# Gate weights cast into SBUF in one step, and three neighbouring transfers re-ordered, in a two-layer encoder trunk

**Trace summary.** One profiled execution on the slowest core, in us unless ns is written; L12 is line 12 of the kernel. 1 busy time (PEld: TensorE's weight loads), 2 busy tenths in 40 slices (PEclk: granted clock), 3 DMA queues, 4 the chain that ended last, 5 costly groups with the idle time before them and its releaser, 6 DMA issues.

```text
span 3285.2 us, 58532 instructions; the slowest of 8 cores (3271.9 to 3285.2 us)
## 1 busy us (share of the span) xinstructions
PE 3179.1 (97%) x18974; PEld 1463.9 (45%) x19216; DVE 2103.2 (64%) x3367; ACT 1406.8 (43%) x2164; POOL 685.4 (21%) x774
## 2 busy tenths in 40 slices
PE   7999996999999999999999999999999999999998
PEld 3444442444444444444444444444444444444443
DVE  4778782648557476484566666678566475575665
ACT  4556541324333243242676777763233242242331
POOL 5665602021120220211000000000220220211202
PEclk9999998999999999999999999999999999999999
DMA  8888889798898897784555454459556455564561
GB/s 146 167 168 193 164 225 213 196 255 213 187 243 208 230 233 212 214 220 147 190 172 161 161 173 164 162 171 274 190 177 201 143 196 164 170 215 134 171 211 62
DMA packets 210503, 615.48 MB, mean 187 GB/s; under 512 B 112192, under 2 KB 112448, under 8 KB 167872
## 3 DMA queue, kind: packets, MB, share of 16 engines
q1 hardware_dynamic: 203040, 544.43, 52.2%
q0 software_dynamic: 7168, 67.29, 15.3%
HBM read 561.50 MB, written 141.56 MB: 214 GB/s over the span
## 4 chain that ended last, share of the span: by engine, by line
PE 89%; DVE 2%; issue 2%; SPq 2%; DMA 2%; ACT 1%; POOL 0%; another core or an unknown queue 0%; DVEq 0%; POOLq 0%; ACTq 0%
PE psb L325 38%; PE psb L491 17%; PE psb L510 13%; PE psb L333 9%; PE psb L647 2%; PE psb L469 1%; PE psb L605 1%; PE psb L610 1%; PE psb L633 1%; PE psb L479 1%; DMA R<-res 1%; PE psb L424 1%; PE psb L639 1%; PE psb L377 1%; SPq L1402 1%
## 5 line engine op out<-in xcount | busy, mean ns | idle before, releaser
L325 PE MATMUL psb<-xb,ring 128*128 128x512 bf16 x6246 | 1376.3, 380 | 10.7 <-DMA ring<-wsrc 3.1
L325 PEld LDWEIGHTS psb<-xb,ring 128*128 128x128 bf16 x6368 | 623.3, 98 | 758.7 <-issue 10.7
L793 ACT ACTIVATE cb<-psb,zero,vec 128x512 f32<-128x512 f32 x352 | 272.9, 775 | 857.9 <-PE psb L325 855.4
L491 PE MATMUL psb<-ring,gbuf 128*128 128x512 bf16 x2587 | 569.3, 379 | 7.1 <-DVE ple L1069 4.3
L491 PEld LDWEIGHTS psb<-ring,gbuf 128*128 128x128 bf16 x2640 | 258.0, 98 | 317.1 <-issue 6.5
L899 DVE TENSOR_TENSOR R<-R,psb 128x512 f32<-128x512 f32 x128 | 83.2, 679 | 461.5 <-PE psb L491 414.3
L854 ACT ACTIVATE Pt<-psb,zero 128x1024 bf16<-128x1024 f32 (+3 forms) x312 | 329.1, 1076 | 101.8 <-PE psb L610 99.4
L785 ACT ACTIVATE ge<-cb,vec 128x512 f32<-128x512 f32 x352 | 253.3, 720 | 228.8 <-DVE cb L1007 228.7
L1252 POOL TENSOR_TENSOR rs<-mv,epst 128x1 f32<-128x1 f32 x128 | 37.5, 293 | 1496.7 <-DVE mv L907 1496.7
L1283 POOL TENSOR_TENSOR R<-R,alpha_t 128x1024 f32<-128x1024 f32 x64 | 149.3, 2355 | 753.2 <-DMA R<-res 753.1
L1004 DVE SCALAR_TENSOR_TENSOR cb<-psb,vec,cb 128x511 f32<-128x511 f32 x352 | 263.7, 749 | 48.4 <-ACT gh L797 15.2
(11 more groups left out here) (121 smaller groups left out, 3057.4 us busy)
## 6 DMA issues: line engine op xcount, KB each, us to landing
ring<-wc SPq DMA_DIRECT2D x304, 1024.0 KB, 6.9
res<-R SPq DMA_DIRECT2D x96, 512.0 KB, 8.6
R<-res SPq DMA_DIRECT2D x96, 512.0 KB, 10.6
wc<-wsrc POOLq DMA_DIRECT2D x46, 1024.0 KB, 15.7
zrow<-zn SPq DMA_DIRECT2D x96, 256.0 KB, 9.2
ring<-wc SPq DMA_DIRECT2D x32, 768.0 KB, 17.1
X<-xN SPq DMA_DIRECT2D x32, 512.0 KB, 13.2
out<-R SPq DMA_DIRECT2D x31, 512.0 KB, 3.0
```

The source lines that it names most:

```text
L325: i = pe.matmul(ps[b], lhsT=w[:, kc * 512 + col:kc * 512 + col + 128], rhs=src[:, kc, :], start=kc == 0, stop=kc == 7)
L491: i = pe.matmul(ps[bs[tb]], lhsT=gbuf[:, j, tb * 128:tb * 128 + 128], rhs=slot(L)[:, j8 * 512:j8 * 512 + 512], start=j == 0, stop=j == NFF ...
L793: act.activation(out=cb[j % 3][:, :], in_=ps[b], func=AF.Identity, bias=zero[:, :], scale=vcol(dw, 2 * NFF + j)).then_inc(*c_act.up((s, t, ...
```

**Old kernel.**

- Median of the runs: 3285.43 us
- Profiled execution, its time: 3286.77 us
- Its span in the profile, slowest of 8 cores: 3285.2 us (cores from 3271.9)
- TensorE matmul (PE) busy: 3179.1 us, 97%
- VectorE (DVE) busy: 2103.2 us, 64%
- ScalarE (ACT) busy: 1406.8 us, 43%
- GpSimd (POOL) busy: 685.4 us, 21%
- SyncE's DMA queue: 544.43 MB, 52.2% of the 16 DMA engines
- GpSimd's DMA queue: 67.29 MB, 15.3% of the 16 DMA engines
- Chain that ended last: PE 89%; DVE, DMA, SyncE's queue and issue 2% each

**Task.**

```python
def reference(x, p, ...):
    for i in range(2):                       # layer 0: pooling + conv mixer, layer 1: chunked attention
        mix = pool_conv_mixer(...) if i == 0 else chunked_rel_attention(...)
        x = layer_norm(DEEPNORM_ALPHA * x + mix, ln_mix_g[i], ln_mix_b[i])
        gate_, val = jnp.split(x @ ffn_w_up[i], 2, axis=-1)            # 1024 -> 2 x 2816
        ffn = (gelu(causal_dwconv(gate_, ...)) * val) @ ffn_w_down[i]  # 2816 -> 1024
        gate = jax.nn.sigmoid(x @ ple_w_gate[i] + ple_b_gate[i])       # the gate weights, 1024 x 1024
        ple = gate * (p[i] @ ple_w_proj[i])                            # 256 -> 1024
        x = layer_norm(DEEPNORM_ALPHA * x + ffn + ple, ln_ffn_g[i], ln_ffn_b[i])
    return x
```

**Change tried.** The gate weights `wg` and the projection `wp` of pass B no longer go by way of the bf16 copy: GpSimd's queue reads their f32 source and writes bf16 straight into SBUF. The six DN blocks of layer 0 are converted within pass A (17 conversions there instead of 16), none in B's first tile, and the rest of the list is spread over tiles 1 to 7. The transposed load of B's second tile moves behind the loads of R. Pass D is unchanged.

```diff
@@ -244,6 +244,8 @@
         lgb_land = C("lgb_land")
         wg_land = C("wg_land")
         wp_land = C("wp_land")
+        wg_cast = C("wg_cast")
+        wp_cast = C("wp_cast")
         bg_land = C("bg_land")
         pb_cast = [C("pb_cast%d" % i) for i in range(2)]
         out_land = [C("out_land%d" % i) for i in range(4)]
@@ -288,10 +290,9 @@
             return dn_pe.at(key[1:]) if key[0] == "dn" else B.filled(key)
 
 
-        to_convert = (list(range(W_B, W_B + DN)) + [W_B + WG, W_B + WG + 1, NBLK] + list(range(W_B + DN, W_B + WG))
-                      + list(range(W_K, W_D + DN)) + [W_D + WG, W_D + WG + 1, NBLK + 1] + list(range(W_D + DN, W_D + WG)))
+        to_convert = (list(range(W_B, W_B + WG)) + list(range(W_K, W_D + DN)) + [W_D + WG, W_D + WG + 1, NBLK + 1] + list(range(W_D + DN, W_D + WG)))
         conv_index = {blk: i for i, blk in enumerate(to_convert)}
-        EARLY = 16
+        EARLY = 17
 
         def converted(blk):
             i = conv_index[blk]
@@ -458,7 +459,7 @@
                                 token_group(("C", NT - 1, "z", tb, h), R8, ao[1], tb, slot(L))
                             release(L, ("C", NT - 1, "z", 3, h))
                 if t == 0:
-                    pe.wait_ge(*wg_land.at(s))
+                    pe.wait_ge(*(wg_cast if s == "B" else wg_land).at(s))
                     pe.wait_ge(*wp_dve.at(s))
                 pe.wait_ge(*pb_cast[t % 2].at((s, t)))
                 for tb in range(4):
@@ -1045,7 +1046,7 @@
                         z_step("C", NT - 1, 2 * (j - 10))
                         z_step("C", NT - 1, 2 * (j - 10) + 1)
                     if t == 0 and j == 20:
-                        dve.wait_ge(*wp_land.at(s))
+                        dve.wait_ge(*(wp_cast if s == "B" else wp_land).at(s))
                         dve.tensor_scalar(out=wp[:, :, :], in0=wp[:, :, :], scalar1=0.5, scalar2=None, op0=ALU.mult).then_inc(*wp_dve.up(s))
                         dve.wait_ge(*bg_land.at(s))
                 product(NFF - 1)
@@ -1282,20 +1283,32 @@
                 pool.wait_ge(*r_land[tb].at((s, t)))
                 pool.tensor_tensor(out=R[tb][:, :], in0=R[tb][:, :], in1=alpha_t[:, :], op=ALU.mult).then_inc(*ra_pool.up((s, t, tb)))
 
+            def cast_proj():
+                pool.wait_ge(*mix_pool.at((NT - 1, 3, "d")))
+                pool.dma_start(out=wp[:, :, :], in_=wpp[0:128, :].rearrange("p (k n) -> p k n", k=2)).then_inc(*wp_cast.up("B", 16))
+
+            def cast_gate():
+                pool.wait_ge(*B.emptied(("A", NT - 1, "z", 3, 1)))
+                for h in range(2):
+                    blk = W_B + WG + h
+                    pool.dma_start(out=wg[:, h, :], in_=wsrc[blk * 128:(blk + 1) * 128, :]).then_inc(
+                        *wg_cast.up(("B", h) if h == 0 else "B", 16))
+
+            def later(t):
+                return EARLY + (2 + 26 * (t - 1) // (NT - 2) if t else 0)
+
             def ffn(s, t):
 
-                lo = (EARLY if t == 0 else 20 + 28 * (t - 1) // (NT - 1)) if s == "B" else 0
-                hi = 20 + 28 * t // (NT - 1) if s == "B" else 0
+                lo, hi = (later(t - 1), later(t)) if s == "B" and t else (0, 0)
                 cut = [lo + (hi - lo) * k // 4 for k in range(5)]
                 if t:
                     convert(cut[0], cut[1])
                     roots(s, t - 1)
                     convert(cut[1], cut[2])
                 elif s == "B":
+                    cast_proj()
                     roots("A", NT - 1)
-                    for i in range(lo, hi):
-                        pool.wait_ge(*B.filled((s, t, "v", 11 + 2 * (i - lo))))
-                        convert(i, i + 1)
+                    cast_gate()
                 if t:
                     convert(cut[2], cut[3])
 
@@ -1431,11 +1444,11 @@
             def load_gate(s):
                 l = LAYER[s]
                 w = FFN_OF[s] + WG
+                sp.dma_start(out=bg[:, :], in_=rows[8 + l, :].partition_broadcast(128)).then_inc(*bg_land.up(s, 16))
+                if s == "B":
+                    return
                 sp.wait_ge(*converted(NBLK + l))
                 sp.dma_start(out=wp[:, :, :], in_=wcp[l * 128:(l + 1) * 128, :].rearrange("p (k n) -> p k n", k=2)).then_inc(*wp_land.up(s, 16))
-                sp.dma_start(out=bg[:, :], in_=rows[8 + l, :].partition_broadcast(128)).then_inc(*bg_land.up(s, 16))
-                if s == "B":
-                    sp.wait_ge(*B.emptied(("A", NT - 1, "z", 3, 1)))
                 for h in range(2):
                     sp.wait_ge(*converted(w + h))
                     sp.dma_start(out=wg[:, h, :], in_=wc[(w + h) * 128:(w + h + 1) * 128, :]).then_inc(*wg_land.up((s, h) if h == 0 else s, 16))
@@ -1460,7 +1473,6 @@
                 if t == NT - 1:
                     for i in range(1, 4):
                         ring_load(W_B + UP + i)
-                    load_xb("B", 1)
                 load_x(t)
                 for tb in range(4):
                     store_r("A", t - 1, tb)
@@ -1482,6 +1494,7 @@
                     ring_load(W_B + DN + 2)
                     load_r("B", 0, 2)
                     load_r("B", 0, 3)
+                    load_xb("B", 1)
                     load_scales("B")
                     for i in range(3, 6):
                         ring_load(W_B + DN + i)
```

**Outcome.** The edit saved 1.0% of the run time.

The changed kernel takes 3249.16, 3250.85 and 3253.27 us, against 3282.14 to 3286.03 us before: the ratio is 0.9896, with a 95% interval of 0.9882 to 0.991, some 34 us less.

What follows compares the result with a forecast made beforehand. The prediction took TensorE, busy for 97% of the span, to bound the kernel. Its terms summed to 19.6 + 3 + 5 - 2 = 26 us won, giving 3259 us, with a range of 3246 to 3280 us.

Steps and rivals of the forecast that it cites:

- TensorE bounds the kernel: Whole kernel: TensorE is busy for 97% of the span, so only idle time at the seam can be won.
- the gain at the seam: Seam between passes A and B: 26 us won, expected to stay because TensorE is the bound from there to the end.
- the 19.63 us wait for the gate weights `wg`: First gate product at the seam: the whole wait of 19.63 us counted as won, with the weights issued near 475 us.
- about 3 us of low clock: Gate products behind the first wait at the seam: about 3 us at the lower clock counted as won.
- `wg` profits from the removed conversions and from a queue of its own: Seam: four conversions gone and an own queue for `wg`; even twice a conversion's 18.0 us lands it at 511 us.
- the wait for `ple`: Fourth gate group at the seam: 9.57 us hanging on R's loads, of which half, 5 us, counted as won.
- the transposed load of the second tile and more conversion in pass A: SyncE's queue held some 11 us ahead of three DN blocks, plus slightly more conversion in pass A: about 2 us lost.
- The strongest way to the other side: Seam: f32 loads land as late as before, transposed load delays DN blocks 11 us, nothing won: 3296 us; slower given 0.09.
- the R term: Seam: R's loads move forward but TensorE asks 20 us sooner, so half of 9.57 us, 5 us, counted as won.

**Why the prediction was right on the time, and which step failed.**

The main cause of the 34 us is that four weight conversions (f32 to bf16, DRAM to DRAM) no longer run at the seam between the mixer pass and the first FFN tile. They took 36 us of all 16 DMA engines there, and what TensorE needed next came late beside them. The kernel before with these four left out, and nothing else of the change, takes 3250 to 3255 us, as the changed kernel does (3249 to 3253). The changed kernel with four extra conversions at the old place, for which nothing waits at the seam, takes 3285.27 us, the time of before.

- That TensorE bounds the kernel and that the gain at the seam would stay to the end: right. From the first down-projection to the end the eight cores take 2717.9 us before and 2718.1 us after in the mean.
- That the 19.63 us wait for the gate weights `wg` would go, with about 3 us of low clock: right. On core 6 they are issued at 460.61 us, 14 us earlier than forecast, and land in 12.2 and 21.1 us, the later one some 30 us ahead of its use. The first two groups of gate products take 4.32 us where they took 7.05 us behind the wait, 2.7 us less.
- That `wg` profits from the removed conversions and from a queue of its own, named side by side: either alone brings the weights in time, but only the first brings the gain. With the old route and no conversions at the seam, the weights landed in a median of 15.9 us, TensorE didn't wait for them, and the whole gain was there. With the new route and four conversions put back, the weights, issued ahead of them at 455 us, were in time as well (16.2 us), but the kernel took 3279.66 and 3282.00 us: the wait had only moved, to 24.13 us for an up-projection block on SyncE's queue. The Trainium skill ("DMA: Bandwidth & Descriptors", Issuing engines are not separate DMA queues) says that transfers run on the same 16 engines whichever engine started them; this pair of runs agrees.
- That the wait for `ple` (the gated product that is added to the residual rows R), which hangs on the loads of R, would be only halved, 5 us: this is the step that failed. R's loads moved forward by 33 us (532.60 to 499.51 us), because the row stores ahead of them landed in 26.9 us instead of 61.7, while TensorE asked for them only 17 us sooner. So its two waits, 9.57 and 2.27 us, went altogether, and with them some 2.6 us of low clock that was not counted: 14.4 us instead of 5. The same cause, the conversions, stood behind the waits for `wg` and for R, and I let it cure one whole and the other by half. (The longer wait fell in the seventh of the eight groups, not in the fourth as the prediction has it; no term changes by that.)
- That the transposed load of the second tile and more conversion in pass A would cost 2 us: the up-projection ended 1.5 us later in the mean of the cores, 2.6 us on core 6. The 11 us counted for the transposed load were those of another tile's; in its new place it held SyncE's queue for 15.62 us, and the down-projection still ran through without a wait. With this load put back the kernel took 3250.45 to 3251.73 us, so these runs can't tell its cost from nothing; the fuller pass A was not tried by itself.

On core 6 the terms came to 19.6 + 2.7 + 14.4 - 2.6 = 34 us, where 19.6 + 3 + 5 - 2 = 26 us had been forecast: the time of 3250.85 us lies inside the range, 5 us from its lower end, though the R term was about a third of what was won there. The strongest way to the other side, f32 loads landing as late as before, did not happen.

**What to carry to other kernels.**

When several loads come late in one stretch, add up what each DMA queue takes of the 16 engines there, and look for the transfer that nothing in that stretch needs so soon. Here one microsecond of engine time taken by DRAM-to-DRAM work cost about one microsecond of the slowest core: 36 us of conversions for 34 us before, and, added to the changed kernel, 20.5 for 19.4 us (1 MB copies), 35.6 for 34.4 us (conversions) and 46.9 for 48.0 and 51.8 us (2 MB copies); in the mean of the eight cores it cost 0.85 to 1 us. Moving the late load to another queue only changed which load was late; moving the bulk work into other stretches cured all of them at once. When two waits may have a common cause, as these two had, work out for each how far its loads move, instead of counting the second one half.

**What the runs showed of the hardware.**

- In a stretch where the DMA engines are busy, a DRAM-to-DRAM transfer from GpSimd's queue took engine time by what it reads and writes together, with or without a change from f32 to bf16: 5.1 us of all 16 engines for a 1 MB bf16 copy (1 + 1 MB), 8.9 us for a conversion (2 + 1 MB), 11.7 us for a 2 MB f32 copy (2 + 2 MB), that is 2.6 to 3.0 us per MB. All eight cores did this at once, and no run here separates the engines' own rate from that of the memory behind them.
- Beside such work SyncE's queue got some 13% of the engines, as the two queues moved about equally many packets and GpSimd's are long ones. These lines give packets, MB and share of the 16 engines; the kernel before, core 6, from 484 to 508 us, while the conversions run:

```profile
q0 software_dynamic: 97, 2.13, 76.8%
q1 hardware_dynamic: 101, 0.60, 13.3%
```

and the changed kernel with four extra 2 MB copies, core 4, from 480 to 520 us:

```profile
q0 software_dynamic: 144, 6.29, 90.0%
q1 hardware_dynamic: 142, 1.03, 14.1%
```

- The first pair gives 3.0 us for a packet of GpSimd's queue and 0.5 us for one of SyncE's (share times 24 us times 16 engines, by packets). On the eight cores of the kernel before the counts in this window are 97 to 110 and 96 to 111. The Trainium skill ("DMA: Bandwidth & Descriptors", Queues, rings and completion order) says that an engine goes round the queues packet by packet; these counts agree.
- SyncE was held at single issues while the engines were behind: for 26.71 us at a row store at 482.02 us before, where the same store took 0.32 us (at 482.18 us) with the four conversions left out. What the program issues next then comes late too.
